# The 512 tokens of normed rows in one piece, and modulation sums by a column of ones

**Trace summary.** The page is one execution under the profiler, slowest core; times in us unless marked ns, Lnnn a source line. Parts: engine busy times, 40 slices in busy tenths (PEclk is TensorE's granted clock), DMA queues, the critical chain, the costliest instruction groups (busy, mean ns, idle before and its releaser), DMA issues.

```text
span 2854.9 us, 37260 instructions
## 1 busy us (share of the span) xinstructions
PE 2594.1 (91%) x14954; PEld 2178.2 (76%) x14954; DVE 1833.6 (64%) x3064; ACT 1070.9 (38%) x1619; POOL 53.3 (2%) x56
## 2 busy tenths in 40 slices
PE   5889999776899799999887989999999999888998
PEld 4749999665799678888664568888778888675998
DVE  3648889644566777677636566666666565766766
ACT  4465447712354532222324342222332222434543
POOL 1000000021000000000000000000000000000000
PEclk8989999988999899999998999999999999899999
DMA  8677886422466455565312035555434444431663
GB/s 272 209 229 219 255 244 176 140 90 70 123 184 185 140 155 156 156 166 141 89 30 69 17 109 148 150 139 152 142 111 140 133 140 120 111 89 30 185 185 111
DMA packets 632560, 407.56 MB, mean 143 GB/s; under 512 B 27751, under 2 KB 588614, under 8 KB 631366
## 3 DMA queue, kind: packets, MB, share of 16 engines
q1 hardware_dynamic: 631712, 404.94, 49.2%
q10 hardware_dynamic: 678, 0.25, 0.0%
HBM read 404.09 MB, written 1.05 MB: 142 GB/s over the span
## 4 chain that ended last, share of the span: by engine, by line
PE 83%; DVE 9%; ACT 4%; DMA 2%; issue 1%; SPq 0%; ACTq 0%; POOL 0%; DVEq 0%
PE ps L1506 71%; DVE tmp L2014 1%; PE ps L1278 1%; PE ps L1516 1%; DVE ada_acc L1781 1%; DVE h_lo L2006 1%; PE ps L1255 1%; PE ps L534 1%; PE ps L797 1%; PE ps L805 1%; PE ps L807 1%; ACT w_hi L1629 1%; DVE w_lo L1764 1%; PE ps L1267 1%; PE ps L1239 0%
## 5 line engine op out<-in xcount | busy, mean ns | idle before, releaser
L1506 PE MATMUL ps<-h_hi,w_hi 128*128 128x258 f32 (+2 forms) x3048 | 1018.9, 334 | 54.2 <-DVE h_lo L2006 44.4
L1629 ACT CAST w_hi<-raw 128x1024 fp32r<-128x1024 f32 (+3 forms) x557 | 555.2, 997 | 1357.8 <-PE ps L1506 1337.9
L1506 PE MATMUL ps<-h_hi,w_lo 128*128 128x258 f32 (+2 forms) x3048 | 1010.1, 331 | 0.0
L1506 PE MATMUL ps<-h_lo,w_hi 128*128 128x258 f32 (+2 forms) x3048 | 1006.4, 330 | 0.0
L1764 DVE TENSOR_TENSOR w_lo<-raw,w_hi 128x1024 fp32r<-128x1024 f32 (+3 forms) x557 | 645.2, 1159 | 298.9 <-ACT w_hi L1629 283.1
L1506 PEld LDWEIGHTS ps<-h_hi,w_hi 128*128 128x128 f32 x3048 | 580.7, 191 | 131.7 <-issue 51.2
L1506 PEld LDWEIGHTS ps<-h_lo,w_hi 128*128 128x128 f32 x3048 | 581.9, 191 | 57.3
L1506 PEld LDWEIGHTS ps<-h_hi,w_lo 128*128 128x128 f32 x3048 | 582.2, 191 | 51.2
L1506 PE MATMUL ps<-a_hi,w_hi 128*128 128x256 f32 (+1 forms) x1056 | 359.3, 340 | 0.5 <-DVE a_lo L1818 0.5
L1506 PE MATMUL ps<-a_hi,w_lo 128*128 128x256 f32 (+1 forms) x1056 | 357.7, 339 | 0.0
L1506 PE MATMUL ps<-a_lo,w_hi 128*128 128x256 f32 (+1 forms) x1056 | 357.4, 338 | 0.0
(11 more groups left out here) (323 smaller groups left out, 2053.8 us busy)
## 6 DMA issues: line engine op xcount, KB each, us to landing
raw<-in_ffn_w_in SPq DMA_DIRECT2D x264, 512.0 KB, 4.5
ada_raw<-in_w_mod SPq DMA_DIRECT2D x120, 512.0 KB, 3.9
raw<-in_ffn_w_out SPq DMA_DIRECT2D x96, 512.0 KB, 4.5
ada_raw<-in_ada_w SPq DMA_DIRECT2D x40, 512.0 KB, 5.2
wide_rows<-in_ada_w SPq DMA_DIRECT2D x40, 512.0 KB, 4.8
raw<-in_ffn_w_out SPq DMA_DIRECT2D x48, 384.0 KB, 3.3
raw<-in_gdn_w_in SPq DMA_DIRECT2D x33, 512.0 KB, 4.2
raw<-in_w_in SPq DMA_DIRECT2D x26, 512.0 KB, 4.0
```

The lines of the kernel that those rows point to most:

```text
L1506: last = mm(to, w[:, slot, k * P:k * P + m], of(v, k), start=(k == 0 and w is w_hi and v is hi), stop=(k == lin.kt - 1 and v is lo))
L1629: nc.scalar.copy(w_hi[:, slot, 0:n], raw[:, slot, 0:n]).then_inc(s_hi, 1)
```

**Starting point.**

| | before |
|---|---|
| time, median of 3 runs | 2849.12 us (2847.95 to 2856.26) |
| the profiled execution | 2856.72 us, its span 2854.9 us |
| PE busy with matmuls | 2594.1 us (91%) |
| PE busy with weight loads | 2178.2 us (76%) |
| DVE busy | 1833.6 us (64%) |
| ACT busy | 1070.9 us (38%) |
| mean granted clock of TensorE | 0.953 |
| moved by DMA | 407.56 MB, mean 143 GB/s |

**Task.**

```python
cond = jax.nn.silu(c)
mod = (cond @ ada_w[layer] + ada_b[layer])[:, None, :]          # first block, 6 x 1024 columns a layer
h = rmsnorm(x, norm_mix_g[layer]) * (1.0 + scale_m) + shift_m
...
m = jax.nn.silu(cond) @ w_mod + b_mod                           # second block, 9 x 1024, for c and for c_ctx
h = modulate(rmsnorm_2(s, norm_g), m, i)
gu = h @ w_in
y = (jax.nn.silu(gu[..., :D_FF]) * gu[..., D_FF:]) @ w_out
return s + 0.5 * gate(m, i) * y
```

**Patch.** The rows of 512 tokens become one piece: `h_hi` and `h_lo` are [128, 8, 516], the second half begins at column 256, where the shift columns of the first half lie when they are in use. The sum over partitions is made by PE alone: `ada_acc` becomes the stationary side, a column of ones the moving side, and each product gives one column of 128 sums; DVE copies 4 or 8 columns. The sum moves back by up to two tiles, not past the last tile before the next unit. A host of more than 12 tiles leaves its first 6 and last 3 tiles without rows. After a scaled norm's sums, DVE makes the split of tile 3 before it waits for the root, no longer after.

```diff
+HOST_MARGIN = 6
@@ def hosted_units(stages):
         tiles = [s.g0 + j for s in stages if isinstance(s, Linear) and s.weight in (first, last) for j in range(s.n)]
+        if len(tiles) > 2 * HOST_MARGIN:
+            tiles = tiles[HOST_MARGIN:-HOST_MARGIN // 2]
         for u in range(count):
...
-            sums[g] = unit0 + u
+            sums[max(g, min(g + 2, b - 1))] = unit0 + u
@@ def build
-        h_hi = sb("h_hi", [P, KD, 2, W], F32R)
-        h_lo = sb("h_lo", [P, KD, 2, W], F32R)
+        h_hi = sb("h_hi", [P, KD, 2 * W], F32R)
+        h_lo = sb("h_lo", [P, KD, 2 * W], F32R)
@@ def tile(lin, j, h_waits):
-                if src != "h":
-                    to, of = ps[0:m, slot, 0:n], lambda v, k: v[:, s0 + k, 0:n]
-                elif half is not None:
-                    to, of = ps[0:m, slot, 0:W], lambda v, k: v[:, k, half, :]
-                elif n == T:
-                    to, of = ps[0:m, slot, 0:T], lambda v, k: v[:, k, 0, 0:T]
-                else:
-                    to, of = ps[0:m, slot, :].rearrange("p (c n) -> p c n", c=2), lambda v, k: v[:, k, :, 0:T]
+                c0, n = (0, n) if half is None else (half * T, W)
...
-                        last = mm(to, w[:, slot, k * P:k * P + m], of(v, k),
+                        last = mm(ps[0:m, slot, 0:n], w[:, slot, k * P:k * P + m], v[:, s0 + k, c0:c0 + n],
@@ def unit_sums(unit):
                 for c in range(1 if unit < SECOND else 2):
                     for q in range(4):
-                        last = tr(ps[:, ADA_A + c, q * P:(q + 1) * P], ada_acc[:, c, q * P:(q + 1) * P], ident)
+                        last = mm(ps[:, ADA_A, 4 * c + q:4 * c + q + 1], ada_acc[:, c, q * P:(q + 1) * P], ones[:, 0:1], start=True, stop=True)
@@ def ada_sum(unit):
-                for c in range(1 if unit < SECOND else 2):
-                    dst = mod1[:, 4 * unit:4 * unit + 4] if unit < SECOND else mod2[:, c, 4 * (unit - SECOND):4 * (unit - SECOND) + 4]
-                    last = V.tensor_reduce(dst, ps[:, ADA_A + c, :].rearrange("p (q n) -> p q n", q=4), AX_X, ALU.add)
+                if unit < SECOND:
+                    last = V.tensor_copy(mod1[:, 4 * unit:4 * unit + 4], ps[:, ADA_A, 0:4])
+                else:
+                    u = unit - SECOND
+                    last = V.tensor_copy(mod2[:, :, 4 * u:4 * u + 4], ps[:, ADA_A, 0:8].rearrange("p (c q) -> p c q", c=2))
@@ vector engine, a tile of a stage, and the norm stage
-                        if nxt:
+                        if nxt and not (j == 0 and after_scaled_norm(st)):
                             split(*nxt)
...
+                    if mode == "scaled":
+                        split(*tile_of(stages[stages.index(st) + 1].g0 + AHEAD))
                     dve.wait_ge(s_rstd, a0["n"] + 1)
```

More of the change, by code:

```diff
@@ L730, in attention_vector @@
                     dve.wait_ge(event("att_hi"), b + 1)
-                    V.tensor_tensor(h_lo[:, b, 0, 0:T], ps[:, 4 + b % 2, 0:T], h_hi[:, b, 0, 0:T].bitcast(F32), ALU.subtract).then_inc(s_h, 1)
+                    V.tensor_tensor(h_lo[:, b, 0:T], ps[:, 4 + b % 2, 0:T], h_hi[:, b, 0:T].bitcast(F32), ALU.subtract).then_inc(s_h, 1)
                 if i == KD + 3:
@@ L1187, in fourier_lo @@
                 dve.wait_ge(event("mixed_hi"), b + i + 1)
-                V.tensor_tensor(h_lo[:, f, c, 0:T], ps[:, 2 + i % 2, 0:T], h_hi[:, f, c, 0:T].bitcast(F32), ALU.subtract).then_inc(event("mixed_lo"), 1)
+                V.tensor_tensor(h_lo[:, f, cols(c)], ps[:, 2 + i % 2, 0:T], h_hi[:, f, cols(c)].bitcast(F32), ALU.subtract).then_inc(event("mixed_lo"), 1)
             for i in range(2 * n_s):
@@ L1218, in mixer_vector @@
                 dve.wait_ge(event("conv_hi"), nb + f + 1)
-                last = V.tensor_tensor(h_lo[:, 2 + f, 0:n_s, 0:T], cv[:, f, 0:tokens].rearrange("p (c n) -> p c n", n=T),
-                                       h_hi[:, 2 + f, 0:n_s, 0:T].bitcast(F32), ALU.subtract)
+                last = V.tensor_tensor(h_lo[:, 2 + f, 0:tokens], cv[:, f, 0:tokens], h_hi[:, 2 + f, 0:tokens].bitcast(F32), ALU.subtract)
             last.then_inc(s_h, 4 * n_s)
@@ L1608, in _, with after_scaled_norm @@
                     mla_tensor(pe, st)
+        def after_scaled_norm(lin):
+            prev = stages[next(n for n, s in enumerate(stages) if s is lin) - 1]
+            return not isinstance(prev, Linear) and prev[0] == "norm" and prev[1] in ("scaled", "both")
         def tile_of(g):
@@ L1675, in epilogue @@
                         to = lin.more["feeds"][1]
[L1676 removed]
+                        A(h_hi[:, j, to * T:to * T + T], x[:, j, 0:T], ACT.Identity, scale=coef[:, 0, 0, j:j + 1]).then_inc(event("scaled_hi"), 1)
                     A(sq[:, j % 2, 0:n], x[:, j, 0:n], ACT.Square).then_inc(s_sq, 1)
@@ L1734, in _ @@
                                 act.wait_ge(s_nt, i + 1)
-                                A(h_hi[:, k, c, 0:T], tmp[:, i % 4], ACT.Identity, bias=coef[:, c, 1, k:k + 1]).then_inc(s_nhi, 1)
+                                A(h_hi[:, k, cols(c)], tmp[:, i % 4], ACT.Identity, bias=coef[:, c, 1, k:k + 1]).then_inc(s_nhi, 1)
                                 i += 1
@@ L1919, in shift_columns @@
                 wide = coef[:, 0, 1].unsqueeze(2).to_broadcast([P, KD, 2])
-                hi, lo = h_hi[:, :, to, T:W], h_lo[:, :, to, T:W]
+                hi, lo = h_hi[:, :, to * T + T:to * T + W], h_lo[:, :, to * T + T:to * T + W]
                 link(dve, V.tensor_copy(hi, wide), "dve")
@@ L1927, in scaled_lo @@
                 to = lin.more["feeds"][1]
-                V.scalar_tensor_tensor(out=h_lo[:, j, to, 0:T], in0=x[:, j, 0:T], scalar=coef[:, 0, 0, j:j + 1],
-                                       in1=h_hi[:, j, to, 0:T].bitcast(F32), op0=ALU.mult, op1=ALU.subtract).then_inc(s_h, 1)
+                V.scalar_tensor_tensor(out=h_lo[:, j, to * T:to * T + T], in0=x[:, j, 0:T], scalar=coef[:, 0, 0, j:j + 1],
+                                       in1=h_hi[:, j, to * T:to * T + T].bitcast(F32), op0=ALU.mult, op1=ALU.subtract).then_inc(s_h, 1)
             def gates_of(lin):
@@ L2005, in lo @@
                             dve.wait_ge(s_nhi, i0 + m + 1)
-                            V.scalar_tensor_tensor(out=h_lo[:, k, c, 0:T], in0=tmp[:, (i0 + m) % 4], scalar=coef[:, c, 1, k:k + 1],
-                                                   in1=h_hi[:, k, c, 0:T].bitcast(F32), op0=ALU.add, op1=ALU.subtract).then_inc(s_h, 1)
+                            V.scalar_tensor_tensor(out=h_lo[:, k, cols(c)], in0=tmp[:, (i0 + m) % 4], scalar=coef[:, c, 1, k:k + 1],
+                                                   in1=h_hi[:, k, cols(c)].bitcast(F32), op0=ALU.add, op1=ALU.subtract).then_inc(s_h, 1)
                         if a0["n"] == 0:
```

23 lines of the change are left out of this document (11 added, 12 removed).

**Forecast.** PE was taken to bound the kernel, full where tiles follow each other. Sums +31.1 us and waits with clock -23.7 us made +7.4 us, added to the median of 2849.1 us: 2856.5 us, range 2841 to 2872.

**After the run.** The edit hardly moved the run time (+0.36%).

The changed kernel takes 2863.7 us (median of 8 runs, 2859.38 to 2866.71), the kernel before, measured beside it, 2851.66 us (8 runs, 2847.95 to 2860.56). The ratio is 1.0036, with a 95% interval of 1.0022 to 1.0049, which holds the 0.3% at which the prediction drew its line. The prediction was 2856.5 us within 2841 to 2872, with "within 0.3%" a little ahead of "slower". The profiled execution took 2864.12 us, its span is 2862.3 us, 7.4 us more than before.

What follows compares the result with a forecast made beforehand.

Steps and rivals of the forecast that it cites:

- What bounds the kernel: Whole kernel: PE, busy 91% of the span, is full where tiles follow each other; work there costs its whole length.
- One piece: Matmuls of 512 columns: one piece instead of two gains nothing, 0 us, with -5 us kept as an end.
- the comparison with the hidden rows: Matmuls of 512 columns: 190 start in 44 us with two-piece rows and 190 with one-piece hidden rows.
- The effect of the start address on the 258 columns: First block's layout: at most 1.4 ns in each of 3 x 1320 matmuls, 5 us; taken as 0.
- The sums on PE: Sums over partitions: 280 one-column products at 0.22 us replace 280 transpositions at 0.109 us, 61.6 - 30.5 = +31.1 us.
- The waits, first feed-forward: First feed-forward: gains of 9.4 us in plain waits, 1.7 us of clock and 3.0 us at its end.
- The end: End of first feed-forward: some 1 us of wait stays, about 1 us comes back next stage; 3 us gain counted.
- The waits, projection: Projection of attention: two waits of 4.3 us go, half the gain taken; 3.0 us of 4.3 + 1.7.
- The waits, second block: Second block: three waits fall away by the margin of 3 tiles, 4.9 us plus 1.7 us of clock.
- The clock: Behind four of the longest waits: 17 us at half speed, worth 8.5 us, go; dual sums cost no clock.
- The rival that the clock falls behind the dual sums: Behind 30 dual sums: 1.7 us each, 51 us, 2908; chance of clock or crowding together 0.17.

Runs made afterwards that it cites:

- turned sums: The changed kernel with its sums made again by transposition on PE and reduction on DVE; 2827.84 us, ratio 0.9903 to the kernel before.
- one-load sums: The changed kernel with `ada_acc` rounded by its last row and two columns of ones, one load and one matmul per product; 2818.21 us, ratio 0.9875.
- The doubled sums: The changed kernel with each sum over partitions made twice, the same columns written again; 2980.36 us, ratio 1.0431.
- the first and the fourth experiment: First: changed kernel with sums by transposition and DVE reduction, 2827.84 us. Fourth: kernel before with only the new margins and later sums, 2828.38 us.
- the two runs: Kernel before with sums later and no margins, 2831.7 us; changed kernel with transposed sums and no margin in the projection, 2827.24 us.
- ones sums alone: The kernel before with nothing changed but the sums, made by a column of ones; 2904.24 us, ratio 1.0169.

**Why the prediction was right, and where not.**

The forecast was +7.4 us, the spans gave +7.4 us and the medians +12.0 us, so the sign, the size and the range were right. That the spans agree to a tenth is luck: the waits of the first feed-forward gave back more than was counted, those of the projection nothing, and one term was missing.

- **What bounds the kernel.** Right. A sum's price appears in the span at its full length, with turned sums as with ones.
- **One piece.** Taken as 0 from two counts of 190 in 44 us, with -5 us as an end. Averages over all such matmuls give -1.0 ns for 512 columns, -3.7 us, and +0.5 ns for 258, +2.0 us: together -1.7 us, near the value taken, but by two effects that partly cancel. The weak step is the comparison with the hidden rows. Counted as finely as one likes, they say "no gain" (233.3 ns against 233.1), since they are one piece but at other addresses, and the run with one-load sums suggests that addresses matter more than pieces (226.9 ns for the same rows 64 bytes on). The effect of the start address on the 258 columns, bounded at 1.4 ns in the prediction, is there and has the other sign.
- **The sums on PE.** +31.1 us forecast, 31.3 us measured. The product of 16 columns was the right row to go by. The figure for short matmuls of the Trainium skill (TensorE: Matmul & The Clock Gate, Back-to-back issue gap) isn't the price here: an estimate from it is 560 x 25 ns = 14 us, while the matmuls, each behind a load of its own, start 0.106 us apart (1.70 us for 16). The doubled sums repeat this price, and the sums with one load pay half of it.
- **The waits, first feed-forward.** 9.4 + 1.7 + 3.0 us forecast; from the start of tile 32 to that of tile 100 the changed kernel is 14.7 us shorter (211.3 us before, 196.6 after), where 9.4 + 1.7 + 3.0 less the sums' 3.2 us would have made it 10.9. The sums there cost 8 x 0.4 = 3.2 us more, so 17.9 us came back. The end was judged too dark: a wait of 1.05 us at tile 95 came as worked out, and about 1 us came back at tile 100 as worked out, but what was counted for it (3 us of 4.70 + 3.4) was too little: the stage of tiles 92 to 99 alone is 5.9 us shorter.
- **The waits, projection.** 3.0 us forecast, none came. The wait of 4.3 us became 3.4 us with 6.8 us at half clock behind it. The step that failed is "I take half of the gain there": nothing came back with ones sums. From the start of tile 0 to that of tile 23 it is 75.6 us before and 77.0 us in the changed kernel, but 71.8 and 72.0 us with turned sums at the new places (the first and the fourth experiment), where no half clock follows the wait of 2 us. So about the forecast gain was there, and the ones sums took it, by their own 1.0 us, a longer wait and the clock behind it. The denser loads, given as the reason for taking only half, aren't borne out: ACT waits nearly as long for weights without the margin (27.2 and 26.7 us in the two runs) as with it (31.0), and in those two runs PE waits for no sum in the projection.
- **The waits, second block.** Gone, all three, as forecast, and the clock behind the one at 1370 us with them. Without the margins they are gone too, so the reason given, the margin of 3 tiles, was not needed: a delay of one or two tiles suffices.
- **The clock.** The four low stretches went, 8.5 us, and one of 6.8 us came, -3.4. The sum of all stretches at half clock fell from 265.6 to 249.1 us; the difference to these places lies in stretches away from the sums. That no dual sum costs clock was right for 30 of 30. The reason given, that 1.41 us of idling and eight transpositions were more than 1.8 us of single columns, held for this kernel, but not as a comparison: 1.41 us with one-column matmuls behind it did cost 6.8 us at half speed. The rival that the clock falls behind the dual sums did not come true here; it does at twice their length.
- **What was missing.** The stages from tile 124 to 132 with the delta rule are 4.7 us longer; in them PE waits 4.6 us for `wide_rows`, before 1.8 us.

```profile
PE ps L537 <- DMA wide_rows<-in_w_mod: 4.6, 2, 2.6
```

No edit touches these loads but for their address, and with turned sums the same wait is 1.9 us. Together: sums +31.3, PE's waits for other engines -19.5, `wide_rows` +2.8, clock -5.1, pieces -1.7 make +7.8, beside the +7.4 us of the spans. The clock is the loosest of these terms (by all stretches at half clock it would be -8.3), so some of this agreement is luck again. Why these loads come later with ones sums (4.6 us in the changed kernel, 5.2 us with ones sums alone) is open. With one-load sums the wait is 1.6 us, so it is no fixed price of ones sums either. That the median is 12.0 us up and not 7.4 shows no error of a step: the execution profiled before lay 5.1 us above its median, the one profiled after 0.4 us.

**What to carry to other kernels.**

Where a matmul has few columns and a stationary side of its own, the load of that side fits its price, so a product with one moving column of plain fp32 costs two loads of 128 columns, twice what a transposition costs; turning the matrix and reducing on an engine with time to spare is cheaper, and a product with a single load costs as much as turning. Where one engine makes an operand that another only has to pick up, moving the pick-up a tile later is worth more than making the pick-up cheaper: here some 25 us from one line, since the wait cost its own length and at times a low clock behind it. Work out how far such a bound (`min(g + 2, b - 1)`) really moves things: it was written as two tiles and gave one. Time a change's parts apart, and in both orders: the places held -26 us, the layout about -2, the ones sums some +35 with the new places (31 of it the sums themselves) and +49 without them, and together they looked like nearly nothing. And look at the distance of matmuls that an edit doesn't name: a new tensor of 8 bytes moved others and changed the distance of their products by 3% up or down.

**What the runs showed of the hardware.**

- A plain fp32 product with one moving column is two matmuls and two loads of 128 x 128, 0.106 us each in a row of 16; with the operand in the rounded format it is one of each, 0.10 us.
- The granted clock fell though PE was busy. Sums of one-column matmuls of 1.70 us without a wait: 1.00 behind all 30. Such sums of 3.5 us without a wait: 0.50 during or shortly behind 28 of 30. A wait of 1.41 us: 1.00 with eight transpositions behind it (two traces of two), 0.50 for 6.8 us with sixteen one-column matmuls (three of three).
- A moving side of 512 columns in two pieces with a gap of two columns starts every 233.1 ns, in one piece every 232.1 ns. The start matters too: 258 columns that begin 2 columns earlier take 120.1 ns instead of 119.3, and with hidden rows 64 bytes further on 512 columns take 226.9 ns instead of 233.3 and 256 columns 120.0 instead of about 116.6 (one trace against eleven; nothing else was changed for them).
